# A new beginning: norm weight as one row, meta tokens last, first matmuls by operand

**Trace summary.** One profiled execution on the slowest core, in us unless ns is written; L12 is line 12 of the kernel. 1 busy time (PEld: TensorE's weight loads), 2 busy tenths in 40 slices (PEclk: granted clock), 3 DMA queues, 4 the chain that ended last, 5 costly groups with the idle time before them and its releaser, 6 DMA issues.

```text
span 424.1 us, 6751 instructions; the slowest of 8 cores (419.1 to 424.1 us)
## 1 busy us (share of the span) xinstructions
PE 395.4 (93%) x2664; PEld 378.1 (89%) x2664; DVE 285.3 (67%) x464; ACT 200.5 (47%) x359; POOL 70.9 (17%) x60
## 2 busy tenths in 40 slices
PE   0899999999999899987999999999999999999993
PEld 0699999998989799987999999999999999998772
DVE  1578260487866637673588884689739898479784
ACT  3577241474617235460357442465246555345562
POOL 3011020020201800029222220212203220000010
PEclk9999999999999899996999999999999999999998
DMA  7985150371723416054012301031102216117941
GB/s 166 316 281 131 13 132 21 84 214 54 169 76 99 113 37 201 2 178 120 2 49 84 117 11 41 27 124 49 51 2 99 99 39 206 51 57 222 302 170 49
DMA packets 12737, 45.15 MB, mean 106 GB/s; under 512 B 1681, under 2 KB 1682, under 8 KB 12706
## 3 DMA queue, kind: packets, MB, share of 16 engines
q1 hardware_dynamic: 12706, 44.73, 35.4%
HBM read 44.20 MB, written 0.52 MB: 105 GB/s over the span
## 4 chain that ended last, share of the span: by engine, by line
PE 73%; DVE 13%; issue 5%; ACT 3%; DMA 3%; SPq 0%; POOL 0%; POOLq 0%; ACTq 0%; DVEq 0%
PE ps L1232 13%; PE ps L1234 13%; PE ps L1233 13%; PE ps L1265 6%; PE ps L1267 6%; PE ps L1266 6%; PE ps L1188 6%; DVE n_lo L890 5%; PE ps L1348 3%; DMA raw_w<-w_chunks 3%; ACT n_hi L705 1%; PE ps L1300 1%; DVE y_an L1149 1%; DVE region L1022 1%; DVE region L1071 1%
## 5 line engine op out<-in xcount | busy, mean ns | idle before, releaser
L1232 PE MATMUL ps<-u_hl,t_hi 128*128 128x346 f32 (+1 forms) x384 | 127.3, 331 | 2.9 <-DVE k_flat L987 2.1
L1234 PE MATMUL ps<-u_hl,t_lo 128*128 128x346 f32 (+1 forms) x384 | 124.7, 325 | 0.0
L1233 PE MATMUL ps<-u_hl,t_hi 128*128 128x346 f32 (+1 forms) x384 | 124.6, 324 | 0.0
L1071 DVE SCALAR_TENSOR_TENSOR region<-region,par 128x346 f32<-128x346 f32 (+1 forms) x108 | 74.5, 690 | 11.7 <-ACT region L834 9.2
L1232 PEld LDWEIGHTS ps<-u_hl,t_hi 128*128 128x128 f32 x384 | 73.5, 191 | 4.1 <-DVE k_flat L987 2.4
L660 POOL TENSOR_TENSOR t_lo<-raw_w,t_hi 128x1024 fp32r<-128x1024 f32 x16 | 39.4, 2467 | 213.2 <-ACT t_hi L705 213.2
L1233 PEld LDWEIGHTS ps<-u_hl,t_hi 128*128 128x128 f32 x384 | 73.4, 191 | 0.1
L1234 PEld LDWEIGHTS ps<-u_hl,t_lo 128*128 128x128 f32 x384 | 73.4, 191 | 0.0
L1265 PE MATMUL ps<-n_hi,u_hl 128*128 128x256 f32 (+3 forms) x240 | 70.2, 293 | 2.5 <-DVE n_lo L890 2.4
L890 DVE TENSOR_TENSOR n_lo<-raw_w,n_hi 128x1024 fp32r<-128x1024 f32 (+1 forms) x48 | 62.1, 1319 | 14.4 <-ACT n_hi L705 14.4
L1267 PE MATMUL ps<-n_hi,u_hl 128*128 128x256 f32 (+3 forms) x240 | 69.1, 288 | 0.0
(11 more groups left out here) (205 smaller groups left out, 533.6 us busy)
## 6 DMA issues: line engine op xcount, KB each, us to landing
raw_w<-w_chunks SPq DMA_DIRECT2D x54, 512.0 KB, 4.3
region<-seq SPq DMA_DIRECT2D x8, 512.0 KB, 10.9
raw_w<-in_w_out SPq DMA_DIRECT2D x8, 512.0 KB, 4.5
region<-in_w_out SPq DMA_DIRECT2D x8, 512.0 KB, 6.2
raw_w<-w_wide SPq DMA_DIRECT2D x2, 544.0 KB, 13.2
gates<-in_norm_w SPq DMA_DIRECT2D x1, 512.0 KB, 7.1
gates<-seq SPq DMA_DIRECT2D x1, 512.0 KB, 7.2
convs<-in_final_norm_w SPq DMA_DIRECT2D x1, 512.0 KB, 8.1
```

What stands on the lines that cost most here:

```text
L1071: ins = eng.scalar_tensor_tensor(dst, raws[i % 2][:, j + ca:j + cb], par[:, R_CW + 16 * j + col:R_CW + 16 * j + col + 1], dst, ALU.mult, A ...
L1232: eng.matmul(dst[:, 0:cb - ca], hi, u_hi[:, k, ca:cb], start=k == 0, stop=False)
L1233: eng.matmul(dst[:, 0:cb - ca], hi, u_lo[:, k, ca:cb], start=False, stop=False)
L1234: ins = eng.matmul(dst[:, 0:cb - ca], lo, u_hi[:, k, ca:cb], start=False, stop=k == KD - 1)
```

**Timings so far.**

| what | value |
| --- | --- |
| time, median of 3 | 425.83 us (424.28 to 426.22) |
| profiled execution, its own time | 425.85 us |
| its span, slowest core | 424.1 us (cores 419.1 to 424.1) |
| TensorE matmuls busy | 395.4 us, 93% of the span |
| VectorE, ScalarE, GpSimd busy | 285.3, 200.5, 70.9 us |
| first matmul-type instruction (a turn) | at 10.37 us |

**Computes.**

```python
h = jnp.concatenate([meta, x], axis=1)            # 16 meta tokens, then 1024 tokens, 1024 wide
u = rmsnorm(h, norm_w[layer])                     # h * rsqrt(mean(h*h) + eps) * norm_w
proj = jnp.einsum('bld,de->ble', u, w_in[layer])
(q, k, v, g_attn, c_b, c_c, c_h, g_conv, z, xbc, dt) = jnp.split(proj, IN_SPLIT_POINTS, axis=-1)
...                                               # attention, short convolution, state space
h = h + jnp.einsum('ble,ed->bld', y, w_out[layer])
return rmsnorm(h, final_norm_w)[:, N_META:]
```

**Change tried.** The norm weight is loaded as one row of 4 KB into one partition; two matmuls with a row of ones spread it into two banks of PSUM, and VectorE copies each half to where the load put it before. Blocks come in the order 1 to 8, then 0. The first scaling and the first turns are cut in two halves, and the first V projection runs its three kinds of matmuls in runs of their own, in the order in which their operands come. The plan's first steps are written out: turns of two blocks stand ahead of the first projection, and the weight loads that took the first two buffers again come after the token loads.

```diff
-SPLITS_AT = {0: 2, 4: 3, 5: 4}
+SPLITS_AT = {4: 3, 5: 4}
+X_ORDER = (1, 2, 3, 4, 5, 6, 7, 8, 0)
+X_AT = {b: i for i, b in enumerate(X_ORDER)}
+X_HOME = (0, 1, 2, 3, 4, 0, 1, 2, 0)
...
+def x_before(i):
+    return max((p for p in range(i) if X_HOME[p] == X_HOME[i]), default=None)
+def x_use(i):
+    return sum(X_HOME[p] == X_HOME[i] for p in range(i + 1))
 def plan():
-    for name, arg in (("x_load", 0), ("x_load", 1), ("norm_load", 0), ("load", 0), ("x_load", 2), ("load", 1), ("x_load", 3),
+    for name, arg in (("norm_load", 0), ("x_load", 0), ("x_load", 1), ("load", 0), ("load", 1), ("x_load", 2), ("x_load", 3),
                       ("x_load", 4), ("load", 2), ("load", 3), ("params_load", 0)):
...
+    for step in norm_rows 0, x_square 0, x_mean 0, x_scale 0, x_square 1, x_mean 1, x_scale 1, split 0, x_turn 0, x_turn 1,
+                x_high 0, x_low 0, split 1, x_square 2, x_mean 2, x_high 1, x_scale 2, x_low 1, x_load 5, x_load 6,
+                x_square 3, x_mean 3      # one s.add each
+    for i in range(CH):
+        s.piece("V", 0, i, ("unit", 0), i == CH - 1)
+        r = i + 2
+        x_turn r, x_load r + XBUFS, x_high r, x_scale r + 1, x_low r      # as far as they exist
+        if r in (3, 4):
+            s.load(r - 3, ("split", r - 3))
+        if r in SPLITS_AT: ...
+        x_square r + 2, x_mean r + 2
...
 # loads
-                    eng.dma_start(norm_row[:, :], norm_w[0, :].partition_broadcast(P)).then_inc(norm_in, 16)
+                    eng.dma_start(norm_row[0:1, :], norm_w).then_inc(norm_in, 16)
...
 # VectorE
+                elif step == "norm_rows":
+                    eng.wait_ge(norm_pe, 1)
+                    eng.tensor_copy(norm_row[:, 0:HALF], norm_ps[0]).then_inc(norm_ok, 1)
...
                     if a == 0:
+                        eng.wait_ge(norm_ok, 1)
+                        eng.scalar_tensor_tensor(x[:, 0:HALF], x[:, 0:HALF], rs[:, 0:1], norm_row[:, 0:HALF], ALU.mult, ALU.mult).then_inc(x_n_first, 1)
+                        eng.wait_ge(norm_pe, 2)
+                        eng.tensor_copy(norm_row[:, HALF:D], norm_ps[1]).then_inc(norm_ok, 1)
+                        eng.wait_ge(norm_ok, 2)
+                        at = slice(HALF, D)
+                    eng.scalar_tensor_tensor(x[:, at], x[:, at], rs[0:n, a:a + 1], norm_row[0:n, at], ALU.mult, ALU.mult).then_inc(x_n, 1)
...
 # TensorE
+            eng.wait_ge(consts, 2)
+            eng.wait_ge(norm_in, 16)
+            for n in range(2):
+                eng.matmul(norm_ps[n], ones[0:1, :], norm_row[0:1, n * HALF:(n + 1) * HALF], start=True, stop=True).then_inc(norm_pe, 1)
             eng.wait_ge(consts, 7)
...
+                        if (kind, n, part) == ("V", 0, 0):
+                            for k in range(KD):
+                                if k % HK == 0:
+                                    eng.wait_ge(unit_hi, k // HK + 1)
+                                eng.matmul(dst[0:r, 0:w], u_hi[:, k, ca:cb], hi[:, k, :], start=k == 0, stop=False)
+                            eng.wait_ge(unit_lo, 1)
+                            for k in range(HK):
+                                eng.matmul(dst[0:r, 0:w], u_hi[:, k, ca:cb], lo[:, k, :], start=False, stop=False)
+                            eng.wait_ge(part_ok, 1)
+                            for k in range(KD):
+                                eng.matmul(dst[0:r, 0:w], u_lo[:, k, ca:cb], hi[:, k, :], start=False, stop=False)
+                            eng.wait_ge(unit_lo, 2)
+                            for k in range(HK, KD):
+                                ins = eng.matmul(dst[0:r, 0:w], u_hi[:, k, ca:cb], lo[:, k, :], start=False, stop=k == KD - 1)
```

More of the change, by code:

```diff
@@ L69 @@
 RAWS_LATE = 5
-XBUFS = 5
-SPLITS_AT = {0: 2, 4: 3, 5: 4}
+SPLITS_AT = {4: 3, 5: 4}
+X_ORDER = (1, 2, 3, 4, 5, 6, 7, 8, 0)
+X_AT = {b: i for i, b in enumerate(X_ORDER)}
+X_HOME = (0, 1, 2, 3, 4, 0, 1, 2, 0)
+XBUFS = max(X_HOME) + 1
 def token_cols(b):
@@ L145, in splits @@
         for _ in range(SPLITS):
-            if self.split == self.limit:
+            if self.split >= self.limit:
                 break
@@ L232, in plan @@
     s.limit = 0
-    for r in range(-2, CH + 1):
-        if 0 <= r < CH:
+    s.add("norm_rows", 0)
+    s.add("x_square", 0)
+    s.add("x_mean", 0)
+    s.add("x_scale", 0)
+    s.add("x_square", 1)
+    s.add("x_mean", 1)
+    s.add("x_scale", 1)
+    s.add("split", 0)
+    s.add("x_turn", 0)
+    s.add("x_turn", 1)
+    s.add("x_high", 0)
+    s.add("x_low", 0)
+    s.add("split", 1)
+    s.split = 2
+    s.add("x_square", 2)
+    s.add("x_mean", 2)
+    s.add("x_high", 1)
+    s.add("x_scale", 2)
+    s.add("x_low", 1)
+    s.add("x_load", 5)
+    s.add("x_load", 6)
+    s.add("x_square", 3)
+    s.add("x_mean", 3)
+    for i in range(CH):
+        s.piece("V", 0, i, ("unit", 0), i == CH - 1)
+        r = i + 2
+        if r < CH:
             s.add("x_turn", r)
@@ L238, in plan @@
             s.add("x_high", r)
[L239 to L242, removed]
+        if r + 1 < CH:
             s.add("x_scale", r + 1)
-        if 0 <= r < CH:
+        if r < CH:
             s.add("x_low", r)
+        if r in (3, 4):
+            s.load(r - 3, ("split", r - 3))
         if r in SPLITS_AT:
@@ L248, in plan @@
             s.splits()
-        if 2 <= r + 2 < CH:
+        if r + 2 < CH:
             s.add("x_square", r + 2)
             s.add("x_mean", r + 2)
-        if r >= 1:
-            s.piece("V", 0, r - 1, ("unit", 0), r == CH)
     s.limit = len(s.chunks)
@@ L474, in build @@
         m_ps = ps[:, 7, :]
+        norm_ps = [st_ps, m_ps]
         u_ps = [ps[:, 2:4, :].rearrange("p b n -> p (b n)"), ps[:, 5:7, :].rearrange("p b n -> p (b n)")]
@@ L481, in build @@
         x_in = [sem(f"x_in{n}") for n in range(XBUFS)]
-        norm_in = sem("norm_in")
+        norm_in, norm_pe, norm_ok, x_n_first = (sem(n) for n in ("norm_in", "norm_pe", "norm_ok", "x_n_first"))
         params_in, real_in = sem("params_in"), sem("real_in")
@@ L589, in _ @@
                 elif step == "x_load":
[L590 to L595, removed]
+                    n = rows_of(X_ORDER[a])
+                    ca, cb = token_cols(X_ORDER[a])
+                    if x_before(a) is not None:
+                        eng.wait_ge(x_tr, x_before(a) + 1)
+                    eng.dma_start(x_buf[X_HOME[a]][0:n, :], seq[ca:cb, :]).then_inc(x_in[X_HOME[a]], 16)
                 elif step == "norm_load":
-                    eng.dma_start(norm_row[:, :], norm_w[0, :].partition_broadcast(P)).then_inc(norm_in, 16)
+                    eng.dma_start(norm_row[0:1, :], norm_w).then_inc(norm_in, 16)
                 elif step == "params_load":
@@ L661, in _ @@
                 elif step == "x_mean":
-                    n = rows_of(a)
+                    n = rows_of(X_ORDER[a])
                     eng.wait_ge(x_ms, a + 1)
@@ L706, in _ @@
                 elif step == "x_square":
-                    n = rows_of(a)
-                    eng.wait_ge(x_in[a % XBUFS], 16 * (a // XBUFS + 1))
+                    n = rows_of(X_ORDER[a])
+                    eng.wait_ge(x_in[X_HOME[a]], 16 * x_use(a))
                     if a > 0:
                         eng.wait_ge(x_sq, a)
-                    eng.activation(z_tok[0:n, :], x_buf[a % XBUFS][0:n, :], ACT.Square, accum_out=ss[0:n, a:a + 1]).then_inc(x_sq, 1)
+                    eng.activation(z_tok[0:n, :], x_buf[X_HOME[a]][0:n, :], ACT.Square, accum_out=ss[0:n, a:a + 1]).then_inc(x_sq, 1)
                 elif step == "x_high":
-                    ca, cb = token_cols(a)
+                    ca, cb = token_cols(X_ORDER[a])
                     eng.wait_ge(x_tr, a + 1)
@@ L742, in _ @@
                     if kind == "V":
-                        r = rows_of(part)
+                        b = X_ORDER[part]
+                        r = rows_of(b)
                         wait_piece(eng, a)
-                        eng.copy(v_tok[0:r, part, n * UW:(n + 1) * UW], src[0:r, 0:UW]).then_inc(free if n == 0 else v_ok, 1)
+                        eng.copy(v_tok[0:r, b, n * UW:(n + 1) * UW], src[0:r, 0:UW]).then_inc(free if n == 0 else v_ok, 1)
                     elif kind == "q":
@@ L895, in _ @@
                 elif step == "x_scale":
-                    n = rows_of(a)
-                    x = x_buf[a % XBUFS][0:n, :]
+                    n = rows_of(X_ORDER[a])
+                    x = x_buf[X_HOME[a]][0:n, :]
+                    at = slice(0, D)
                     eng.wait_ge(x_rs, a + 1)
                     if a == 0:
-                        eng.wait_ge(norm_in, 16)
-                    eng.scalar_tensor_tensor(x, x, rs[0:n, a:a + 1], norm_row[0:n, :], ALU.mult, ALU.mult).then_inc(x_n, 1)
+                        eng.wait_ge(norm_ok, 1)
[5 more added lines that the diff above has]
+                    eng.scalar_tensor_tensor(x[:, at], x[:, at], rs[0:n, a:a + 1], norm_row[0:n, at], ALU.mult, ALU.mult).then_inc(x_n, 1)
                 elif step == "x_low":
```

(31 more changed lines are left out.)

**Outcome.** New time over old: 0.9942, so faster.

The changed kernel takes 423.37 us (median of 11 runs), the kernel before 425.45 us beside it; the ratio is 0.9942, with a 95% interval of 0.9925 to 0.9958, so some 2.5 us are gone.

The account below looks back on a forecast made before the run. TensorE was taken to bound the kernel nearly from its first full block, so only the start could pay: 24.6 - 17.8 - 3.8 = 3.0 us, less 0.4 for waits, 2.6 us gained, so 423.2 us, between 421.2 and 425.0.

Parts of the forecast that it names:

- the norm weight's late arrival at the first scaling: At the start, before the change: the spread norm weight delays the first VectorE scaling; no separate size given.
- the queue: At the start: one 512 KB transfer leaves the queue ahead of the weights, whose second half landed 11.90 us after issue.
- That only the start can pay: Whole kernel: TensorE, busy 93% of the span, bounds it, so the change pays or costs only before TensorE runs without pause.
- The new start, a chain through VectorE: Start: VectorE is the limit, two full blocks scaled by about 12 us; eight turns at the slow pace bring 13.6 us.
- The first 24 matmuls, half of them slow, done by 17.8 us: First full block's projection: 24 matmuls, about half at 0.21 us, end near 17.8 us; the next turns began at 24.63 before.
- The meta tokens come back later for 3.8 us: Meta block, moved later: 24 matmuls at 0.12 us and turns of at most 0.87 us, 2.9 + 0.9 = 3.8 us.
- 0.4 us taken off for waits as VectorE runs closer ahead: Through the nine blocks: VectorE runs closer ahead of TensorE, so 0.4 us of the gain is taken off for waits.
- the prediction's way to a slower kernel: Nine blocks: VectorE no longer keeps ahead, TensorE waits 0.6 us in each, 5.4 us, about 428.6 us; slower by over 0.5%: 0.05.
- That the order of blocks is a mere move of work: Meta block: its work is not saved but moved to where its 24 matmuls cost 0.12 us each, not 0.21.

**Why the prediction was right, and where its steps missed.**

It named 423.2 us, between 421.2 and 425.0; 423.37 us were measured. The place of the gain and its main step held; that the number came so close is in part luck, as the terms below show.

**The main cause.** The gain comes from taking one load out of the queue: the norm weight spread over 128 partitions, 512 KB, which stood ahead of the first weights. With the one-row load alone, in the old order of work, the unit after the first projection starts at 46.6 us, against 49.2 before and 46.5 with the whole change; the ratio to the kernel before is 0.9961 (0.9938 to 0.9985), against 0.9942 for the whole. With the old load put back and all else changed it starts at 49.3 us and the ratio is 1.0021. The prediction gave two reasons, the norm weight's late arrival at the first scaling and the queue. The second is the one: with the norm weight there early, an added load of the same kind that nothing reads undoes the gain (49.4 us, ratio 1.0012). The Trainium skill, page "DMA: Bandwidth & Descriptors", section "Queues, rings and completion order", says that each DMA engine takes its descriptors in the order of its ring; the trace agrees, the block behind the added load came 3.2 us later.

**That only the start can pay.** Held. From the beginning of the second unit (the projection behind the first) to the last matmul it is 366.2 us before and 365.9 us after (medians of eight cores). The reason given for it, that TensorE once running leaves the chain only for short waits, was too strong: of the whole chain before, TensorE holds 73% and VectorE 13%. The change left those stretches alone.

**The new start, a chain through VectorE.** Held: it had the first two full blocks scaled by about 12 us (11.7 measured on the slowest core) and turned by 13.6 us (13.74).

**The first 24 matmuls, half of them slow, done by 17.8 us.** Missed by 0.7 us on the slowest core: 20 of the 24 went at about 0.21 us, and they were done at 18.46 us. Over the eight cores they were done between 16.3 and 18.5 us, 17.5 in the median, so the term fits the middle core. (By the prediction's own figures, 12 at 0.21 us and 12 at 0.12 behind 13.6 us, it should have read 17.6.)

**The meta tokens come back later for 3.8 us.** Mis-sized: 2.7 us of matmuls and 0.6 us of turns, 3.3 us, since eight turns of 16 rows took 0.59 us against 0.87 for 128 rows.

**0.4 us taken off for waits as VectorE runs closer ahead.** Not found: from 20 to 30 us TensorE was busy 10.00 of 10 us, from 30 to 40 us 9.83, with 0.2 us put down to "issue", as before the change. Nor did VectorE fall behind by 0.6 us in each block, as the prediction's way to a slower kernel had it. So the sum on the slowest cores is 24.6 - 18.5 - 3.3 = 2.8 us in place of 3.0 - 0.4 = 2.6; what was too long and what was too short nearly cancelled. On these two cores the second unit began 2.6 us earlier (47.38 against 49.99); the 0.2 us between are not accounted for.

**That the order of blocks is a mere move of work.** Not quite. With the meta tokens first again and all else changed, the second unit starts 1.0 us earlier (45.5 us, its cores from 44.6 to 46.2, against 45.8 to 47.4). The first block begins at the slow pace in either order, its first 8 matmuls taking 1.71 us on both slowest cores; with the 16 tokens first, TensorE starts its projection 1.1 us sooner (medians 12.2 and 13.3 us), as one full block less has to be scaled ahead of it. So the rest of the change beside the norm row and the order of blocks (scaling and turns in halves, two turns ahead, the first matmuls by operand), which the prediction did not price by itself, seems to bring about 1 us: 45.5 us with the meta tokens first, 46.6 with the norm row alone. The new order of blocks takes about as much away. The times show neither: the ratio with the meta tokens first is 0.9946 (0.9930 to 0.9962), and its interval overlaps that of the norm row alone and that of the whole change. The order of the first 24 matmuls is worth about 0.6 us by the medians of one execution each; that is not settled.

**What to carry to other kernels.**

At the start, count what stands in the load queue ahead of the first operands; a constant row of 4 KB, spread over 128 partitions by its load, puts 512 KB there, while one row, two matmuls and two copies use engines that still wait. When several parts of a change come together, run each part alone: here one carried nearly all of the gain, and another, by the trace, gave back what the rest seems to have brought.

**What the runs showed of the hardware.**

The same 512 KB took longer in the queue when one row of 4 KB was read 128 times: 3.2 us of delay for the next block, against 2.0 us for 128 different rows (medians of eight cores, one execution each; the ratios, 1.0012 and 0.9999, do not tell the two apart). And it did not take long on every core. Two cores of the run with the spreading load put back, core 0 and then core 4, in windows (stretch, its length, busy time and count of PE, PEld, DVE, ACT and POOL, granted clock, DMA share, GB/s):

```profile
2.00:9.00 7.00, 0.00 (x0) 0.00 (x0) 0.15 (x1) 1.44 (x4) 1.86 (x7) 1.00 0.95 183
```

```profile
2.00:9.00 7.00, 1.09 (x5) 1.12 (x6) 1.56 (x3) 1.98 (x5) 1.86 (x7) 1.00 0.95 303
```

With the DMA engines equally busy (0.95), one core moved 183 GB/s and the other 303. Cores 4 and 6 of that run, at 303 and 317 GB/s, began the second unit at 46.8 and 46.6 us, as early as in the changed kernel; the other six, at 152 to 208 GB/s, at 48.8 us or later. The kernel before shows the same, on other cores: 0 and 5, at 287 and 284 GB/s, began the second unit at 47.1 and 47.7 us, the other six, at 160 to 200 GB/s, at 48.8 us or later. With 128 different rows all eight cores lie within 0.7 us of each other. Why some cores are spared was not found out.

TensorE's pace at the start does not show in the granted clock of the profile. On the changed kernel's slowest core, windows with the same columns:

```profile
9.00:16.00 7.00, 5.84 (x27) 5.04 (x26) 5.68 (x8) 6.08 (x9) 1.09 (x2) 1.00 0.99 333
...
20.00:30.00 10.00, 10.00 (x88) 10.00 (x87) 7.66 (x10) 7.43 (x13) 1.09 (x2) 1.00 0.38 133
```

Both stretches read 1.00, and yet a matmul of 256 columns took 1.71 / 8 = 0.21 us in the first, 1.2 columns per ns, and 0.12 us in the second, 2.1 per ns. From 11.77 us on TensorE worked without a pause; its steps were slow until 17.98 us and fast from there. On core 2 of the same execution TensorE worked without a pause from 10.83 us on, and the steps turned fast earlier: its first 8 matmuls took 1.59 us, the next 4 only 0.47. The Trainium skill, page "TensorE: Matmul & The Clock Gate", section "Part 1: The HAM clock gate (the "warmup" mystery)", gives 1.2 GHz as the state at rest, which activity releases to 2.4 GHz. Here 1.2 columns per ns is the first of these two levels, and 2.1 per ns can only belong to the second; the column of the profile reads 1.00 for both.
